# Three of eight latent tiles through all experts block by block, the others by gathered rows

### Which function is being tuned?

```python
def peer(h, wq, k1, k2, u_tab, v_tab):          # tables: 16384 x 1024 each
    def block(xb):                              # 128 tokens
        q = (xb @ wq).reshape(T, PEER_HEADS, PEER_DQ)
        s1 = jnp.einsum('thd,kd->thk', q[..., :half], k1)
        s2 = jnp.einsum('thd,kd->thk', q[..., half:], k2)
        v1, i1 = lax.top_k(s1, PEER_TOPK)
        v2, i2 = lax.top_k(s2, PEER_TOPK)
        cand = (v1[..., :, None] + v2[..., None, :]).reshape(T, PEER_HEADS, PEER_TOPK * PEER_TOPK)
        vs, flat = lax.top_k(cand, PEER_TOPK)
        e = (jnp.take_along_axis(i1, flat // PEER_TOPK, axis=-1) * PEER_NKEYS
             + jnp.take_along_axis(i2, flat % PEER_TOPK, axis=-1))
        gate = jax.nn.softmax(vs, axis=-1)
        a = jnp.einsum('td,thkd->thk', xb, u_tab[e])
        w = gate * jax.nn.gelu(a, approximate=False)
        return jnp.einsum('thk,thkd->td', w, v_tab[e])
```

### Which lines change?

In `peer_stage` the latent tiles are split. Tiles 0, 4, 5, 6 and 7 are gathered as before; tiles 1, 2 and 3 (384 tokens) go through all 16,384 experts in 128 blocks of 128: TensorE multiplies a block of U (turned on the host) with the tokens, ScalarE takes the gelu, VectorE multiplies by a gate matrix that is zero where a token did not pick the expert, and TensorE multiplies with the block of V and accumulates in PSUM.

The work stands in two loops. In the first, of 64 groups of two picks, tile 0 is gathered, weighted through diagonals as before, while the residuals, norms and transposes of all other tiles and 39 choices of experts are made (tiles 0 to 4 have 40), one in each group; from group 40 on, the gate matrices are made: for every dense token two 128 x 128 one-hot rows on VectorE, multiplied on TensorE, copied out of PSUM by ScalarE, and stored in DRAM. The second loop has 256 groups of two picks for tiles 4 to 7. There VectorE also adds the weighted V rows, and no diagonals are made. The 128 blocks are spread over these groups, eight in fifteen groups, and so are the last 24 choices. The ring has seven slots instead of eight; activations of the tiles pass through DRAM.

```diff
+GATHERED = (0, 4, 5, 6, 7)
+DENSE = (1, 2, 3)
...
-    RING = 8
+    RING = 7
     DIAG = 2
     GROUP = 2
+    T_GROUPS = PICKS // GROUP
+    LAST = (len(GATHERED) - 1) * T_GROUPS
+    EARLY_CHOICES = (NT - 1 - 3) * PH
+    G_FIRST, G_EACH = 40, 4
+    def block_at(b):
+        return 4 + (b * 15) // 8
+    def choice_at(c):
+        tile, head = divmod(c - EARLY_CHOICES, PH)
+        return tile * T_GROUPS + 6 + 7 * head
...
             @block.sync
...
+                for b in range(BLOCKS):
+                    if b >= 2:
+                        sp.wait_ge(*a_done.at(b - 1))
+                    sp.dma_start(u_ring[:, b % 2], t["u_turned"][b]).then_inc(u_in[b % 2].sem, 16)
+                    if b % PER_LOAD == 0:
...
+                        sp.dma_start(gates_in[:, load % 2], t["gates"][load].rearrange("p c n -> p (c n)"))\
+                            .then_inc(g_in[load % 2].sem, 16)
+                    if b >= 2:
+                        sp.wait_ge(*y_done.at(b - 1))
+                    sp.dma_start(v_ring[:, b % 2], t["uv"][b * P:(b + 1) * P, D:2 * D]).then_inc(v_in[b % 2].sem, 16)
...
             @block.gpsimd
...
+                        if row >= RING:
+                            before = row - RING
+                            if before < PICKS:
+                                pool.wait_ge(*summed.at(before + 1))
+                            else:
+                                pool.wait_ge(*added.at(before - PICKS + 1))
...
             @block.tensor
...
+                def make_gates(batch):
+                    pe.wait_ge(*rows_ready.at(batch + 1))
+                    if batch >= 2:
+                        pe.wait_ge(*gates_kept.at(batch - 1))
+                    for k in range(BATCH):
+                        last = nc.tensor.matmul(ps_g[batch % 2][:, k * P:(k + 1) * P], onehot_rows[:, batch % 2, 1, k],
+                                                onehot_rows[:, batch % 2, 0, k], start=True, stop=True)
+                    last.then_inc(gates_made.sem, 1)
...
+                for g in range(T_GROUPS):
+                    if g + 1 < EARLY_CHOICES:
+                        score(g + 1)
+                    for n in range(1, NT - 1):
+                        if g in mix_groups(n):
+                            mix_half(n, mix_groups(n).index(g))
+                    if g >= G_FIRST:
+                        for e in range(G_EACH):
+                            make_gates((g - G_FIRST) * G_EACH + e)
...
+                    if g + 2 < EARLY_CHOICES:
+                        query(g + 2)
...
+                def first_product(b):
+                    pe.wait_ge(*u_in[b % 2].at(16 * (b // 2 + 1)))
+                    if b:
+                        pe.wait_ge(*acted_on.at(b))
...
+                    for k in range(KC):
+                        last = nc.tensor.matmul(ps_a, u_ring[:, b % 2, k, :], dense_h[:, k, :], start=(k == 0),
+                                                stop=(k == KC - 1))
+                    last.then_inc(a_done.sem, 1)
+
+                def second_product(b):
+                    pe.wait_ge(*w_ready.at(b + 1))
+                    pe.wait_ge(*v_in[b % 2].at(16 * (b // 2 + 1)))
...
+                    for i in range(ND):
+                        for a in range(2):
+                            last = nc.tensor.matmul(y_sum[i][:, a * BANK:(a + 1) * BANK], acted[:, b % 2, i * P:(i + 1) * P],
+                                                    v_ring[:, b % 2, a * BANK:(a + 1) * BANK], start=(b == 0),
+                                                    stop=(b == BLOCKS - 1))
+                    last.then_inc(y_done.sem, 1)
+
+                for b in range(BLOCKS):
+                    for c in range(EARLY_CHOICES, CHOICES):
+                        if query_before(c) == b:
+                            query(c)
+                        if query_before(c) == b - 1:
+                            score(c)
+                    first_product(b)
+                    if b:
+                        second_product(b - 1)
+                second_product(BLOCKS - 1)
...
             @block.scalar
...
+                def gelu_block(b):
+                    act.wait_ge(*a_done.at(b + 1))
+                    if b >= 2:
+                        act.wait_ge(*y_done.at(b - 1))
+                    nc.scalar.activation(acted[:, b % 2], ps_a, ACT.Gelu).then_inc(acted_on.sem, 1)
+
+                for q in range(LAST):
+                    gelu_rows(T_GROUPS + q)
...
+                    for b in blocks_of(q + 1):
...
+                        gelu_block(b)
...
             @block.vector
...
+                def add_row(row):
...
+                    dve.drain()
+                    if row % PICKS:
+                        nc.vector.scalar_tensor_tensor(out=sums, in0=value, scalar=weight, in1=sums, op0=ALU.mult,
+                                                       op1=ALU.add).then_inc(added.sem, 1)
...
+                def spread_picks(batch):
...
+                    for k in range(BATCH):
+                        one = slice(first + k, first + k + 1)
+                        nc.vector.tensor_scalar(onehot_rows[:, batch % 2, 1, k], names, turned_picks[:, i, 1, one], None,
+                                                ALU.is_equal)
+                        last = nc.vector.tensor_scalar(onehot_rows[:, batch % 2, 0, k], names, turned_picks[:, i, 0, one],
+                                                       turned_picks[:, i, 2, one], ALU.is_equal, ALU.mult)
+                    last.then_inc(rows_ready.sem, 1)
...
+                for g in range(T_GROUPS):
+                    dot_row(2 * g, h2)
+                    dot_row(2 * g + 1, h2).then_inc(dotted.sem, 1)
...
+                    if 1 <= g <= EARLY_CHOICES:
+                        if g < EARLY_CHOICES:
+                            choose_halves(g)
+                        if g > 1:
+                            normalise(g - 1)
+                        if g < EARLY_CHOICES:
+                            choose_sums(g)
+                            choose_experts(g)
...
+                    if g >= G_FIRST:
+                        for e in range(G_EACH):
+                            spread_picks((g - G_FIRST) * G_EACH + e)
+                    weigh(g)
+
+                for q in range(LAST + 1):
...
+                        dot_row(2 * group, h2_of[(j + 1) % 2])
+                    if q:
+                        weigh(group - 1)
...
+                        add_row(2 * group - 2)
+                    if q < LAST:
+                        dot_row(2 * group + 1, h2_of[(j + 1) % 2]).then_inc(dotted.sem, 1)
+                    if q:
+                        add_row(2 * group - 1)
...
+                    for b in blocks_of(q):
+                        weigh_block(b)
+                    for c in range(EARLY_CHOICES, CHOICES):
+                        if q == choice_at(c):
+                            choose_halves(c)
+                        if q == choice_at(c) + 1:
+                            choose_sums(c)
+                        if q == choice_at(c) + 2:
+                            choose_experts(c)
```

More of the change, by code:

```diff
@@ L1457, in _, with __init__, at, peer_stage @@
                     body(h)
-def peer_stage(nc, ctx, t, ident, room, cx, wo, gfin, wo_in):
-    NL = NT - 1
-    RING = 8
+class Count:
+    def __init__(self, sem, base):
+        self.sem, self.base = sem, base
+    def at(self, n):
+        return self.sem, self.base + n
+GATHERED = (0, 4, 5, 6, 7)
+DENSE = (1, 2, 3)
+ND = len(DENSE)
+BLOCKS = KEYS
+PER_LOAD = 4
+PART = 32
+PARTS = ND * P // PART
+BATCH = 4
+BATCHES = ND * P // BATCH
+def peer_stage(nc, ctx, t, ident, room, cx, wo, gfin, wo_in, first_place, second_place):
+    RING = 7
     DIAG = 2
-    UNIT = TOPK
     GROUP = 2
[L1466 to L1477, removed]
+    PICKS = PH * TOPK
+    T_GROUPS = PICKS // GROUP
+    LAST = (len(GATHERED) - 1) * T_GROUPS
+    EARLY_CHOICES = (NT - 1 - 3) * PH
+    CHOICES = (NT - 1) * PH
+    G_FIRST, G_EACH = 40, 4
+    BESIDE_QUERY = 6
+    def mix_groups(n):
+        return 4 * n - 2, 4 * n - 1
+    def block_at(b):
[3 more added lines that the diff above has]
+        return tile * T_GROUPS + 6 + 7 * head
+    def blocks_until(q):
+        return sum(block_at(b) <= q for b in range(BLOCKS))
+    def query_before(c):
+        return blocks_until(choice_at(c) - 6)
+    def blocks_of(q):
+        return [b for b in range(BLOCKS) if block_at(b) == q]
+    def dense(n):
+        return n in DENSE
+    def choice_of(j, h):
+        return GATHERED[j] * PH + h
+    D_FINISH = (block_at(BLOCKS - 1) + 4, block_at(BLOCKS - 1) + 6, block_at(BLOCKS - 1) + 8)
     with ExitStack() as own:
@@ new lines, in mix_stores, with store_part @@
+                def mix_stores(n):
+                    store_x1(n)
+                    sp.wait_ge(*normed.at(n + 1))
+                    sp.dma_start(t["h2"][n], next_h[:]).then_inc(h2_out.sem, 16)
```

(168 more changed lines are left out.)

532 lines of the change are left out of this document (284 added, 248 removed).

### What does the profiler show before the change?

The page is one execution under the profiler, slowest core; times in us unless marked ns, Lnnn a source line. Parts: engine busy times, 40 slices in busy tenths (PEclk is TensorE's granted clock), DMA queues, the critical chain, the costliest instruction groups (busy, mean ns, idle before and its releaser), DMA issues.

```text
span 3431.0 us, 33551 instructions
## 1 busy us (share of the span) xinstructions
PE 2951.3 (86%) x10092; PEld 1500.9 (44%) x10092; DVE 2502.3 (73%) x5989; ACT 950.7 (28%) x2427; POOL 1496.0 (44%) x1312
## 2 busy tenths in 40 slices
PE   6998999966888898889888888888889888888887
PEld 5864444433444344444434444444444434444442
DVE  3667898877767767777777777777777777777765
ACT  2312222222223222222222232223222322233222
POOL 0004555524445444444444444444444444445443
PEclk9999999988999999999999999999999999999999
DMA  9646998889999999999999999999999999999998
GB/s 394 217 154 264 341 362 305 313 295 404 419 406 414 418 413 413 415 412 411 411 420 403 418 397 420 410 419 410 418 416 406 414 420 401 409 405 415 420 414 331
DMA packets 227666, 1316.55 MB, mean 384 GB/s; under 512 B 24672, under 2 KB 44704, under 8 KB 94880
## 3 DMA queue, kind: packets, MB, share of 16 engines
q0 software_dynamic: 184320, 1208.04, 86.7%
q1 hardware_dynamic: 43168, 106.37, 8.3%
HBM read 1304.31 MB, written 10.01 MB: 383 GB/s over the span
## 4 chain that ended last, share of the span: by engine, by line
DVE 33%; PE 20%; DMA 16%; issue 3%; ACT 3%; DVEq 2%; POOL 0%; POOLq 0%
DMA room<-in_uv,expert 16%; DVE room L1901 15%; PE banks L1661 8%; PE acc L1661 7%; PE banks L1630 3%; PE banks L1609 2%; DVE wt L1812 2%; ACT gelu L1718 2%; DVE work L1792 1%; DVE work L1796 1%; DVE picked L1799 1%; DVE ind L1760 1%; DVE ind L1753 1%; ACT diag L1724 1%; DVE work L1754 1%
## 5 line engine op out<-in xcount | busy, mean ns | idle before, releaser
L1595 POOL DMA_INDIRECT room<-in_uv,expert x1024 | 1235.9, 1207 | 1417.0 <-PE acc L1661 604.0
L1901 DVE CUSTOM_DVE_ANT_0 room<-room,h 128x1024 f32<-128x1024 f32 x1024 | 1230.4, 1221 | 370.3 <-DMA room<-in_uv,expert 368.7
L1661 PE MATMUL acc<-room,diag 128*128 128x512 f32 x2048 | 970.6, 622 | 186.0 <-ACT diag L1724 185.7
L1661 PE MATMUL banks<-room,diag 128*128 128x512 f32 x2048 | 969.5, 622 | 186.6 <-ACT diag L1724 186.5
L1661 PEld LDWEIGHTS acc<-room,diag 128*128 128x128 f32 x2048 | 389.7, 198 | 718.8 <-issue 718.1
L1661 PEld LDWEIGHTS banks<-room,diag 128*128 128x128 f32 x2048 | 390.5, 198 | 714.7 <-issue 714.5
L1724 ACT ACTIVATE diag<-ident,wt 128x128 f32<-128x128 f32 x1024 | 376.5, 397 | 489.7 <-PE banks L1661 209.8
L1718 ACT ACTIVATE gelu<-dot 128x2 f32<-128x2 f32 x512 | 104.4, 204 | 1217.0 <-DVE dot L1901 1215.8
L1129 PE MATMUL banks<-hT_then_w_out,w 128*128 128x512 f32 x736 | 331.4, 609 | 11.1 <-ACT seen L1261 3.6
L1117 POOL DMA_INDIRECT room<-in_uv,cexpert x252 | 240.8, 955 | 166.1 <-DVE acc L1347 84.4
L1812 DVE SCALAR_TENSOR_TENSOR wt<-gelu,rz,ex 128x2 f32<-128x2 f32 x512 | 113.1, 221 | 264.2 <-ACT gelu L1718 264.2
(11 more groups left out here) (323 smaller groups left out, 1989.8 us busy)
## 6 DMA issues: line engine op xcount, KB each, us to landing
w<-in_w_in SPq DMA_DIRECT2D x49, 512.0 KB, 6.7
room<-in_w_ada SPq DMA_DIRECT2D x12, 2048.0 KB, 17.0
room<-in_uv,expert POOLq DMA_INDIRECT x1024, 11.5
room<-in_wq SPq DMA_DIRECT2D x8, 1024.0 KB, 9.4
wq<-in_wq SPq DMA_DIRECT2D x1, 7168.0 KB, 24.9
xt<-in_x SPq DMA_DIRECT2D x9, 512.0 KB, 18.9
out_y<-x SPq DMA_DIRECT2D x9, 512.0 KB, 8.5
room<-in_w_out SPq DMA_DIRECT2D x2, 2048.0 KB, 11.9
```

Of the source, the lines that this page charges most:

```text
L1595: nc.gpsimd.indirect_dma_start(out=uv[:, k % RING, :], out_offset=None, in_=t["uv"], in_offset=bass.IndirectOffsetOnAxis(ap=expert[:, h % ...
L1661: last = nc.tensor.matmul(acc[i % 2][:, a * BANK:(a + 1) * BANK], diag[:, k % DIAG, :], uv[:, k % RING, D + a * BANK:D + (a + 1) * BANK], ...
L1901: last = nc.vector.tensor_tensor_reduce(out=uv[:, k % RING, 0:D], in0=uv[:, k % RING, 0:D], in1=h2[:], scale=1.0, scalar=0.0, op0=ALU.mult ...
```

### How fast was the old version?

| | |
|---|---|
| time, median of 3 runs (lowest, highest) | 3433.0 us (3427.12, 3435.51) |
| span of the profiled execution | 3431.0 us |
| busy: TensorE, VectorE, ScalarE, GpSimd | 2951.3, 2502.3, 950.7, 1496.0 us |
| HBM read and written | 1304.31 and 10.01 MB |
| packets of the gathers (software queue) | 1208.04 MB, 86.7% of 16 engines' span |
| chain that ended last, largest shares | VectorE 33%, TensorE 20%, DMA 16% |

### Did it help?

Run time went up by 1.4%.

| | before | after |
|---|---|---|
| time, median of 4 runs each | 3431.43 us | 3479.14 us |
| ratio to before, 95% interval | | 1.0138 (1.0113 to 1.0163) |
| span of the profiled execution | 3431.0 us | 3467.0 us |
| HBM read | 1304.31 MB | 1072.57 MB |

The kernel reads 232 MB less, writes 37 MB more (46.71 against 10.01) and takes 1.4% longer. The time before has one run more than the median above. The page after, three lines of the 40 slices (86.7 us each): TensorE's granted clock and the DMA share in tenths (9 is 90% or more), and GB/s.

What follows compares the result with a forecast made beforehand. The first part was summed from VectorE's work; in the second DMA, VectorE and TensorE were all nearly full. 784 + 765 + 1800 + 20 for the tail gives about 3370 us, between 3270 and 3490.

Steps and rivals of the forecast that it cites:

- The start at 784 us: Before the first loop: the first latent dot starts at 784 us, the first term of the sum.
- The first loop, 765 us: One gathered tile: choices 464 us, residuals and modulations 50, gate groups 230, stores and change-over 20; about 765 us.
- The second loop, 1800 us and 20 for the tail: Four gathered tiles beside 128 blocks: VectorE 1685 us, DMA 1715, TensorE 1500; with 5% added 1800, then 20 for the tail.
- forecast at 708 MB: Second loop: DMA moves some 708 MB, at 413 GB/s 1715 us.
- 1685 was forecast: Second loop, VectorE: picks 1285 us, weights 65, block gating 65, 24 choices 220, finishes 50; 1685 us.
- the transfers and VectorE are nearly even: Second loop: DMA 1715 us, VectorE 1685; with TensorE at 1500, all three called nearly full.
- The 5% added for hand-overs: Second loop: 5% added because three nearly full engines hand work to each other, giving 1800 us.
- The forecast's 160 MB less overall: Whole kernel: about 160 MB less moved, with gate matrices written and read included.
- The strongest way to slower: Seven-slot ring, two-block buffers and in-order ScalarE bind 256 groups at 7.6 us: 1946 us, end about 3515; slower 0.22.

### Why was the forecast wrong in direction, and where its sum was right?

The forecast was 3370 us, 1.8% faster; the kernel took 3479.14 us, inside the range of 3270 to 3490 but 1.4% slower than before. The main cause of the longer time is the first loop, and in it 163 us in which VectorE stood waiting for other engines: two changes in the order of the work alone took 118 us off the kernel. Gathering one tile beside 39 choices, the seven mixings (the mixer's last product for each later tile) and the gate matrices took 920 us (783 to 1703 in the trace), where one of eight equal tiles had taken 329 before (784 to 3418). That is 591 us more. The other seven tiles and the tail took 1764 us instead of 2318, 554 less. The balance of these, with a start 1 us earlier, is the 36 us between the two spans.

Point by point:

- *The start at 784 us* held: the first latent dot stands at 783.01.
- *The first loop, 765 us.* This step failed. It added up VectorE's instructions as if they ran back to back: 514 us for 39 choices with the residuals, 230 for 24 gate groups, 20 for the change-over. The work itself was priced well (a choice's step 2.9 us, a dot 1.22; 920 less the 163 is 757 us), but waiting for other engines stood at nothing in the sum, and VectorE waited 163 us: 86 for a gelu, 70.5 for a made batch of gates, 6.6 at the change-over. With the mixings set five groups apart instead of four, and a reload moved to suit, the kernel took 3426.09 us, 53 less. With TensorE's, ScalarE's and VectorE's steps of a gate group put in another order it took 3415.22. With both it took 3360.64 us, 2.1% faster than before, and the first loop 809 us. None of these runs leaves out any work. The forecast was missed by 109 us; the two edits win back 118. That this lands near 3370 is in part luck: what stays of waits in the first loop (809 us against 765) is offset by the second, 1769 us there, forecast with the tail at 1820.
- *Why it waits.* The mixer's rows were asked for only behind the store of the turned tile before, and TensorE, whose matmuls ran in the order of the program, stood still until they landed (45.2 us in six places); the picks, the next query and, through ScalarE's copy of that query, a gelu that was ready to be taken stood behind it. In a gate group the diagonals stood behind the fourth copy of gates although the weights were ready, and the picks behind the diagonals held up the next batch. Each engine had time to spare: VectorE was busy 76% of the first loop, TensorE 75%.
- *The second loop, 1800 us and 20 for the tail.* It took 1764 with the tail. Its transfers, forecast at 708 MB, came to 704 (1764 us at 399 GB/s); VectorE was busy 1569 us where 1685 was forecast. That the transfers and VectorE are nearly even held: with 66 MB less to read it fell only to 1699 us. The 5% added for hand-overs, 85 us, was too much: the loop took 29 us more than 1715 for the transfers and 20 for the tail, and the DMA share was 0.99. The forecast's 160 MB less overall was too little (232 read less, 37 written more, 195 net), but did not enter its sum.
- *The strongest way to slower* was put in the second loop, groups of 7.6 us bound by an in-order ScalarE, 3515 us. The mechanism was near the right one and the loop the wrong one: the second loop took 6.9 us a group with the tail, and in it, where weights are taken a group late, VectorE waits 81 us for gathered rows and 24 us for the block's gelu in all; in the first, where a group's weights need its own gelu, it binds.
- *The clock.* TensorE's stalls also slowed TensorE: in half a mixing and in a group's picks, read in short stretches, the granted clock was 0.50 (1.2 GHz) right behind a wait and 1.00 (2.4 GHz) some microseconds into the passes. In the gate groups the mean granted clock was 0.82, and the eight passes of a group's picks took 5.3 to 5.9 us in 18 of 24 groups where they take 3.6 at the full clock. By our estimate from these durations, that is 34 us on the chain of the gate groups, and 9 in their new order, where the mean was 0.92; no run separates the clock from the order. The page "TensorE: Matmul & The Clock Gate" of the Trainium skill says (Part 1: The HAM clock gate) that the gate is set by how busy TensorE has been. The trace agrees: the same matmuls, put into a stretch 64 us shorter with less idle time between them, ran at 0.92 instead of 0.82. The forecast's sum for the first loop had no term for TensorE.

What stays open: 30.5 us of waiting for a gelu, fourteen waits of at most 3.3 us, are left in the first loop with both edits; putting the mixing behind the picks and the query was not tried. Nor was it tried to spread the 40 choices over a longer gathered stretch, although in the improved kernel the transfers still run at half their rate (201 GB/s) for 563 us.

### What carries over to other kernels?

When work that was spread over a long stage is packed into a short one, add up the chain once round the group, not the busiest engine's instructions: what an engine's in-order queue puts between a result and its use counts as a dependency. A wait whose releaser was itself held by something else (a gelu held by a query's copy, held by picks, held by a load) is mended by moving the load or the step, at no cost in work: here 118 us of 3479, part of it by a TensorE clock that rose with the new order. And bytes saved are worth their time only where the transfers set the pace, and only as far as the next engine: 66 MB, 165 us at the measured rate, brought 64 us in a stage whose DMA share was 0.99 and in which VectorE was busy 89%.

### What was not expected of the hardware?

A one-hot row of 128 x 128 on VectorE cost 283 ns with one operation and 339 with two, and could start every 0.20 and 0.25 us: 173 us for the 768 rows of 384 tokens. Half a mixing, sixteen passes of 512 columns, took 7.0 us when TensorE had been at work and 9.0 to 10.1 us right after it had stood waiting for 5.7 to 8.8 us (granted clock 0.50 at first, 1.00 later), so a wait for a load cost 2 to 3 us beyond itself. With the mixings five groups apart no pass of a mixing took longer than 596 ns, where the longest had taken 1223.
